# A two-layer diffusion backbone with expert rows from HBM on one core: the order of the first block's modulation tiles and routing

**Trace summary.** One profiled execution on the slowest core, in us unless ns is written; L12 is line 12 of the kernel. 1 busy time (PEld: TensorE's weight loads), 2 busy tenths in 40 slices (PEclk: granted clock), 3 DMA queues, 4 the chain that ended last, 5 costly groups with the idle time before them and its releaser, 6 DMA issues.

```text
span 2453.7 us, 22382 instructions
## 1 busy us (share of the span) xinstructions
PE 1958.4 (80%) x6922; PEld 1087.4 (44%) x6922; DVE 1635.3 (67%) x3513; ACT 836.6 (34%) x2564; POOL 899.4 (37%) x772
## 2 busy tenths in 40 slices
PE   7984989998639877788988788889986787787776
PEld 5672755674215422245543365557532232232222
DVE  0149878889993444654885675787999874644444
ACT  2422457332313222353332326542332332322222
POOL 0002445524403333343334431534354463343441
PEclk9995899999869999999999899999998999999999
DMA  9949999989939999999999996999999999999996
GB/s 397 421 176 405 372 421 421 417 335 406 395 149 396 422 421 422 421 394 408 414 421 408 422 390 260 372 420 401 417 402 415 422 417 422 417 423 421 421 422 290
DMA packets 141190, 956.70 MB, mean 390 GB/s; under 512 B 15760, under 2 KB 24080, under 8 KB 26768
## 3 DMA queue, kind: packets, MB, share of 16 engines
q0 software_dynamic: 110592, 805.36, 79.9%
q1 hardware_dynamic: 29472, 146.82, 15.1%
q10 hardware_dynamic: 1008, 3.11, 0.3%
HBM read 952.86 MB, written 2.36 MB: 389 GB/s over the span
## 4 chain that ended last, share of the span: by engine, by line
PE 33%; DMA 31%; DVE 25%; ACT 5%; issue 3%; POOL 1%; SPq 0%; DVEq 0%; ACTq 0%; POOLq 0%
DMA uv_rows<-in_peer_uv,experts 29%; PE acc L810 16%; PE pair L835 8%; DVE uv_rows L1374 8%; PE pair L845 2%; DVE arena L1291 2%; PE pair L875 2%; POOL uv_rows L703 1%; DMA wtiles<-in_w_in 1%; DVE top_i L1288 1%; DVE top_i L1297 1%; PE pair L734 1%; DVE picked L1327 1%; ACT arena L1002 1%; DVE arena L1325 1%
## 5 line engine op out<-in xcount | busy, mean ns | idle before, releaser
L810 PE MATMUL acc<-uv_rows,diag 128*128 128x512 f32 x2648 | 1256.7, 624 | 314.3 <-ACT diag L1036 301.1
L703 POOL DMA_INDIRECT uv_rows<-in_peer_uv,experts x768 | 899.2, 1171 | 1519.3 <-PE acc L810 1200.2
L1374 DVE CUSTOM_DVE_ANT_0 uv_rows<-uv_rows,h_tok 128x1024 f32<-128x1024 f32 x768 | 925.0, 1223 | 521.5 <-DMA uv_rows<-in_peer_uv,experts 517.3
L810 PEld LDWEIGHTS acc<-uv_rows,diag 128*128 128x128 f32 x2648 | 506.1, 198 | 1015.2 <-issue 538.3
L1023 ACT ACTIVATE gelu<-dots 128x2 f32<-128x2 f32 x384 | 78.1, 203 | 1042.4 <-DVE dots L1374 1041.3
L1036 ACT ACTIVATE diag<-consts,weight 128x128 f32<-128x128 f32 x662 | 227.5, 386 | 14.9 <-PE acc L810 14.5
L835 PE MATMUL pair<-wtiles,hT 128*128 128x256 f32 x912 | 210.2, 391 | 22.2 <-DMA wtiles<-in_w_in 11.0
L835 PEld LDWEIGHTS pair<-wtiles,hT 128*128 128x128 f32 x912 | 179.4, 197 | 59.4 <-issue 20.6
L1027 ACT ACTIVATE weight<-gelu,gates 128x1 f32<-128x1 f32 x768 | 184.2, 287 | 12.6
L845 PE MATMUL pair<-hT,wtiles 128*128 128x256 f32 (+1 forms) x928 | 165.9, 338 | 1.5 <-DMA sktiles<-in_sub_keys 1.5
L1360 DVE SCALAR_TENSOR_TENSOR dve_sum<-uv_rows,weight,dve_sum 128x1024 f32<-128x1024 f32 x104 | 133.5, 1284 | 45.8 <-ACT weight L1027 40.3
(11 more groups left out here) (116 smaller groups left out, 1329.4 us busy)
## 6 DMA issues: line engine op xcount, KB each, us to landing
wtiles<-in_peer_wq SPq DMA_DIRECT2D x29, 1024.0 KB, 9.1
wtiles<-in_w_mod SPq DMA_DIRECT2D x25, 1024.0 KB, 9.8
uv_rows<-in_w_mod SPq DMA_DIRECT2D x23, 1024.0 KB, 19.5
wtiles<-in_w_in SPq DMA_DIRECT2D x23, 1024.0 KB, 9.1
uv_rows<-in_peer_uv,experts POOLq DMA_INDIRECT x768, 16.7
wtiles<-in_w_out SPq DMA_DIRECT2D x12, 1024.0 KB, 12.1
uv_rows<-in_w_in SPq DMA_DIRECT2D x5, 1024.0 KB, 28.8
uv_rows<-in_w_out SPq DMA_DIRECT2D x4, 1024.0 KB, 13.3
```

The costliest lines, as they stand in the source:

```text
L703: pool.indirect_dma_start(out=uv_rows[:, slot, :, :].rearrange("p t d -> p (t d)"), out_offset=None, in_=i["peer_uv"], in_offset=bass.Indi ...
L810: last = nc.tensor.matmul(acc[:, half, :], diag[:, summed_before(n)[0] % DIAGS, :], uv_rows[:, slot, 1, half * 512:(half + 1) * 512], star ...
L1374: nc.vector.tensor_tensor_reduce(out=uv_rows[:, slot, 0, :], in0=uv_rows[:, slot, 0, :], in1=h_tok[:, q % 3, :], scale=1.0, scalar=0.0, op ...
```

**Starting point.**

| what | us |
|---|---|
| median of 3 runs | 2458.32 |
| lowest, highest | 2450.08, 2469.28 |
| the profiled execution, its own time | 2455.55 |
| its span, first to last instruction | 2453.7 |
| TensorE busy (80%) | 1958.4 |
| VectorE busy (67%) | 1635.3 |
| ScalarE busy (34%) | 836.6 |
| DMA packets moved | 956.70 MB |

**Reference program.**

```
sh1, sc1, g1, sh2, sc2, g2 = split(silu(cond) @ w_mod[l] + b_mod[l])
x = LN(ALPHA * x + g1 * TokenMix(x * (1 + sc1) + sh1))
x = LN(ALPHA * x + g2 * PEER(x * (1 + sc2) + sh2))
```

```
q = (xt @ w_q).reshape(n, 8, 2, 128)
s = einsum('nhpc,hpkc->nhpk', q, sub_keys)
top_s, top_i = top_k(s, 16)
cand = top_s[:, :, 0, :, None] + top_s[:, :, 1, None, :]
best_s, best_j = top_k(cand.reshape(n, 8, 256), 16)
gates = softmax(best_s)
a = einsum('tkd,td->tk', u_tab[experts], x)
out = einsum('tk,tkd->td', gates * gelu(a), v_tab[experts])
```

**Modification.** The list of steps and what hangs on it are altered in these places; the tables `PLACES` and `SUMMED_BY_DVE` are new throughout.

- Fewer modulation steps stand in mix 0 (`EARLY_FILL`, `LATER_FILL`); some stand behind block 0's first scores, and the last 20 steps (16 tiles, the last four parts of layer 1) between the routing steps of block 2 (`woven`).
- The scores of a head are a step of their own (`sc`). In block 0 the first scores come ahead of the second query tile, and h2's second half behind that tile; the routing follows the query tiles by two heads (`AHEAD`).
- Blocks 0 and 1 route their first two heads one by one (`SINGLE_HEADS`). The gates are a piece of their own (5), which stands behind the next `top`; GpSimd waits for the experts (`experts_ready`), ScalarE for the gates.
- Block 0 has its own scratch: scores in `h_tok` of the two other blocks, candidates and hits elsewhere in `arena`. `mix_start(1)` is woven with the rest of its routing; the wait for the routing moves from the first projection of mix 1 to its first attention step.
- The ring slots serve tiles up to query tile 4 of mix 0 (44 tiles), the last of them in the highest slots.
- The bias comes in one DMA of 1 MB, laid out by token on the host. Layer 0's cached keys and values are loaded by ScalarE after the first transposes.
- Sub-keys of heads 3 to 7 are loaded by ScalarE when a slot's scores are done, not by SyncE.
- A norm makes two passes: (z - mean) x gain, then x inverse root + offset.
- VectorE adds 35 rows of block 0 and 49 of block 3; `ADDED_AFTER` is 2.

By the new tables, VectorE has done 32 dots at the end of block 0's routing (before: 10), 104 at the first `top` of block 1 (before: 104) and 169 at the end of block 2's routing (before: 148). TensorE's sum stands at row 406 before the first attention step of mix 3 and at 422 before step 8 of it (before: 406 and 416).

```diff
-PICK_PIECES = 5
+LAST = PART_H + 3
+def parts_of(q):
+    return [(0, 1), (1, 2), (2, 4), (4, 6), (6, 8)] if q in SINGLE_HEADS else [(0, 2), (2, 4), (4, 6), (6, 8)]
+def gates_of(q, h):
+    return [("pick", q, n, LAST) for n, (lo, hi) in enumerate(parts_of(q)) if hi == h]
...
 def head_steps(q, h):
-    part = h // PART_H
-    ends = [("pick", q, part, piece) for piece in range(PART_H, PICK_PIECES)]
-    return [("top", q, h), ("pick", q, part, h % PART_H)] + ends * (h % PART_H == PART_H - 1)
+    part, lo, hi = part_of(q, h)
+    ends = [("pick", q, part, piece) for piece in range(PART_H, LAST)]
+    return [("top", q, h)] + gates_of(q, h) + [("pick", q, part, h - lo)] + ends * (h == hi - 1)
...
+EARLY_FILL = {"qkT": 1, "att": 1, "four": 1}
+LATER_FILL = {("outp", 0, 3): 2, ("ln1", 0, 0): 1, ("ln1", 0, 1): 1, ("ln1", 0, 2): 1, ("h2", 0, 0): 2, ("wq", 0, 0): 1,
+              ("sc", 0, 0): 4, ("wq", 0, 2): 1, ("wq", 0, 3): 1, ("wq", 0, 4): 1, ("wq", 0, 5): 1, ("wq", 0, 6): 1, ("wq", 0, 7): 1}
+AHEAD = 2
+def first_queries():
+    steps = query_steps(0, AHEAD)
+    steps.insert(steps.index(("wq", 0, 2)), ("h2", 0, 1))
+    steps.insert(steps.index(("wq", 0, 1)), steps.pop(steps.index(("sc", 0, 0))))
+    return steps
...
+    s += woven(queries[last + 1:], mix_start(1))
+    s += beside(0, mix_middle(1) + mix_end(1) + query_steps(1))
-    s += beside(1, route_steps(2) + fill + mix_start(2))
+    s += beside(1, woven(route_steps(2), fill) + mix_start(2))
...
-    return (n - 1) % (WSLOTS + EARLY_SLOTS)
+    return (n - 1 - EARLY_TILES) % (WSLOTS + EARLY_SLOTS)
...
                     sp.wait_ge(ln_done, ln_before(step))
-                    for row in range(4):
-                        at = ROWS_MAX_DIFF - row
-                        to = bias[row % 2 * GRID_W:(row % 2 + 1) * GRID_W, row // 2]
-                        sp.dma_start(to.rearrange("p h (j c) -> p h j c", j=4), i["rpb"][l, :, :, at:at + 4, :]).then_inc(bias_landed, 16)
+                    sp.dma_start(rows[:, :], i["rpb"][l]).then_inc(bias_landed, 16)
...
-                    if k % PER_PART == 0:
-                        pool.wait_ge(route_ready, PICK[(q, k // PER_PART)])
+                    part, first_head, _ = part_of(q, k // TOPK)
+                    if k == first_head * TOPK:
+                        pool.wait_ge(experts_ready, PICK[(q, part)])
...
                 elif part == 2:
+                    dve.wait_ge(ln_rows_landed, 32 * ROW_LOADS[("ln1" if which == 1 else "ln2", q)][0])
+                    link(nc.vector.scalar_tensor_tensor(out=z, in0=z, scalar=mean_var[:, 0:1], in1=ln_rows[:, 0, :],
+                                                        op0=ALU.subtract, op1=ALU.mult))
+                else:
                     dve.wait_ge(root_ready, ROOTS[("ln1" if which == 1 else "ln2", q)])
                     link(nc.vector.reciprocal(rroot[:, 0:1], root[:, 0:1]))
-                    link(nc.vector.tensor_scalar(z, z, mean_var[:, 0:1], rroot[:, 0:1], ALU.subtract, ALU.mult))
...
+                    nc.vector.scalar_tensor_tensor(out=x, in0=z, scalar=rroot[:, 0:1], in1=ln_rows[:, 1, :],
+                                                   op0=ALU.mult, op1=ALU.add).then_inc(ln_done, 1)
```

More of the change, by code:

```diff
@@ L143, in head_steps, with query_steps, woven @@
 def head_steps(q, h):
-    part = h // PART_H
-    ends = [("pick", q, part, piece) for piece in range(PART_H, PICK_PIECES)]
-    return [("top", q, h), ("pick", q, part, h % PART_H)] + ends * (h % PART_H == PART_H - 1)
-def query_steps(m):
+    part, lo, hi = part_of(q, h)
+    ends = [("pick", q, part, piece) for piece in range(PART_H, LAST)]
+    return [("top", q, h)] + gates_of(q, h) + [("pick", q, part, h - lo)] + ends * (h == hi - 1)
+def query_steps(m, ahead=0):
     q = BLOCKS[m][0]
     steps = []
[L154 to L158, removed]
+    for n in range(R_H + 1 + ahead):
+        if n < R_H:
+            steps += in_halves("wq", m, n)
+        if 1 <= n <= R_H:
+            steps += [("sc", m, n - 1)]
+        if n > ahead:
+            steps += head_steps(q, n - 1 - ahead)
+    return steps + gates_of(q, R_H)
+def woven(a, b):
+    out, done = [], 0
+    for k, step in enumerate(a):
+        until = len(b) * (k + 1) // len(a)
+        out += [step] + b[done:until]
+        done = until
+    return out
 def route_steps(q):
-    return [s for h in range(R_H) for s in head_steps(q, h)]
+    return [s for h in range(R_H) for s in head_steps(q, h)] + gates_of(q, R_H)
 def beside(q, steps):
@@ L191, in build_schedule @@
     fill += [t for part in range(6) for t in modulation_steps(1, part)]
[L192 to L197, removed]
[L199 removed]
+    s += filled_in(mix_start(0) + mix_middle(0), fill, EARLY_FILL)
+    queries = first_queries()
+    last = queries.index(("sc", 0, R_H - 1))
+    for step in mix_end(0)[:-1] + queries[:last + 1]:
+        s.append(step)
+        for _ in range(LATER_FILL.get(step, 0)):
+            s.append(fill.pop(0))
+    s += woven(queries[last + 1:], mix_start(1))
+    s += beside(0, mix_middle(1) + mix_end(1) + query_steps(1))
+    s += beside(1, woven(route_steps(2), fill) + mix_start(2))
     s += beside(2, mix_middle(2) + mix_end(2) + query_steps(2))
@@ L302, in routes_before @@
 def routes_before(step):
-    return sum(s[0] == "pick" and s[3] == PICK_PIECES - 1 for s in SCHEDULE[:SCHEDULE.index(step)])
+    return sum(s[0] == "pick" and s[3] == LAST for s in SCHEDULE[:SCHEDULE.index(step)])
 PLACES = {
@@ L435, in tile_arrival, with sk_arrival @@
     slot = slot_of(n)
-    return slot, 16 * sum(2 if k[0] == "wq" else 1 for k, v in TILES.items() if slot_of(v) == slot and v <= n)
+    return slot, 16 * sum(slot_of(v) == slot and v <= n for v in TILES.values())
+def sk_arrival(m, n):
+    return 16 * (m * len(range(n % SK_SLOTS, R_H, SK_SLOTS)) + n // SK_SLOTS + 1)
 CONST = {}
```

229 lines of the change are left out of this document (126 added, 103 removed), and 57 rows, old and new, of the table PLACES.

**Predicted.** The DMA engines were taken as the bound, so only their idle time, some 125 us, could be won. Terms -12 + 5 - 32 - 10 - 3 - 1 = -53 took 2455.6 to 2403 us, forecast 2380 to 2430, outer range 2360 to 2445.

**Effect.** New time over old: 0.9532, so faster.

| | us |
|---|---|
| before, median of 4 runs | 2456.45 (2450.08 to 2469.28) |
| after, median of 4 runs | 2341.64 (2339.30 to 2349.73) |
| ratio, 95% interval | 0.9532 (0.9487 to 0.9577) |
| the profiled execution after, its own time | 2342.3 |
| its span | 2340.5 |

The change is 113 to 115 us faster. I had forecast 53, with 2360 as the low end.

The account below looks back on a forecast made before the run.

Parts of the forecast that it names:

- the three gaps: Inner stretches where the DMA stands partly idle: 130 to 180 us (31.5 idle), 517 to 737 (48), 1500 to 1540 (25.6).
- routing of blocks 1 and 2: Block 1's first top to block 2's routing end: woven tiles and more rows cut idle DMA from 48 to 16 us, -32.
- first gap: 130 to 180 us, ahead of the first gather: idle DMA shrinks from 31.5 to about 19 us, -12, bounds -2 and -22.
- mix 3: Its attention, 1500 to 1540 us: the new table frees 16 rows instead of 10 in steps 0 to 8, -10.
- block 0's routing: Routing beside its rows: TensorE's table stands at row 10, DMA has 15 us of work in 25, +5.
- bias: Two position bias loads: one transfer each instead of four avoids lost DMA rate, -3, bounds 0 and -8.
- norm: In the tail, the last norm has two passes instead of three, -1.
- the four steps: Way to the first gather: fewer modulation steps 10, norm 5.2, h2 to scores 7.1, one-head routing 8.3; 30.6 us in all.
- All three gaps close to their bounds: Rival: the gaps gain 22, 45 and 25 us, with bias and norm -96, giving 2360; chance 0.14.
- TensorE's order: Rival in block 2's routing: modulation steps wait for rows copied by ScalarE, ten waits cost 68 us, giving 2471; chance 0.10.
- Only the first block: Rival: the routing stage and mix 3 gain nothing, -11 in all, giving 2445; chance 0.18.
- One of my signs: Routing stage: the forecast is wrong if GpSimd there still waits some 150 us for TensorE.

Follow-up runs that it names:

- e1: Changed kernel with the 16 modulation tiles of layer 1's last four parts behind block 2's routing again, not between its steps: 2384.65 us, ratio to before 0.9687.
- e7: Changed kernel with those 16 tiles behind block 2's routing again and rows held there at the progress of the kernel before: 2394.65 us, ratio 0.9744.
- c0: Changed kernel with nothing edited, run again as the yardstick: 2346.89 us (six runs).
- e5: Changed kernel with rows held at the progress of the kernel before from block 2's third top to its routing's end, tiles still woven: 2358.26 us, ratio 0.9581.
- b0: Kernel before with nothing edited, taken again for a second profile: 2453.14 us, ratio 0.9990.
- f3: Kernel before with the one-DMA bias alone: 2440.32 us, ratio 0.9932.

**Why the prediction was wrong.**

The direction and the places were right: the three gaps, the stage's length and the kind of work that fills them. What failed is the step from each gap to its term. The largest is the routing of blocks 1 and 2: "with waits", 16 of its 235 us were to stay idle, and 9 were lost by rate, in place of 59 (by the share it had counted 48). The first gap closed by 26 us and not 12, mix 3's by 19 and not 10. Outside the three gaps the sum had +1, and 18 us were won there.

| term | forecast | lost by rate, before to after | price when undone |
|---|---|---|---|
| first gap | -12 | 35 to 9 | nine steps 12 to 17, first head alone 16 |
| block 0's routing | +5 | 10 to 6 | not tried |
| routing of blocks 1 and 2 | -32 | 59 to 9 | tiles 38 to 43, rows 11 to 17, both 52 |
| from there to mix 3 | 0 | 18 to 7 | not tried but for the bias |
| mix 3 | -10 | 27 to 8 | 22 to 27 |
| bias | -3 | in the stretches above | 4 (13 to 17 in the kernel before) |
| norm | -1 | in the stretches above | 7 (0 to 5 in the kernel before) |
| sum | -53 | 181 to 68, all stretches | -113 measured |

**First gap.** The way to the first gather was forecast 30.6 us shorter, to 147. In five profiles with block 0's old order it went out at 168.3 to 177.8 (the middle one 172.4), in nine with the new one at 140.1 to 150.0 (the middle one 143.3), 29.1 us sooner by the middle ones, so the sum of the four steps held. Between the two profiles of the result it comes 37.7 us sooner: the second to fourth step gave 5.7, 5.9 and 8.3 (forecast 5.2, 7.1 and 8.3; in the 7.1, 142.69 to 146.84 is 4.15 and not 4.3), the first 17.8 in place of 10 (block 0's norm has its root's input at 116.0, not 133.8). What failed is what was then taken for the idle DMA: some 19 us, from 130 until the gather near 147 has its effect. The windows after:

```profile
130.00:135.00 5.00, 5.00 (x76) 2.96 (x68) 4.10 (x20) 2.54 (x9) 0.00 (x0) 1.00 0.88 357
135.00:140.00 5.00, 5.00 (x47) 5.00 (x47) 4.51 (x16) 1.10 (x5) 0.00 (x0) 1.00 0.02 7
140.00:145.00 5.00, 5.00 (x48) 5.00 (x47) 0.00 (x0) 1.93 (x5) 3.89 (x4) 1.00 0.62 195
145.00:150.00 5.00, 5.00 (x53) 4.29 (x52) 3.45 (x16) 0.90 (x4) 3.84 (x4) 1.00 1.01 410
```

The tiles run on to about 134 us, the gather goes out at 140, and between them some 9 us are lost. So the gap shrank by 26 us, not 12. My bound was -22.

**+5 in block 0's routing.** It did not come: 180 to 467 us stands at a share of 1.01, and by rate the stage lost 6 us in place of 10. TensorE took the extra rows (263 of 287 us busy, 92%), where I had feared 95%.

**Routing of blocks 1 and 2.** Nearly each number was right: a stage of 235 us (467.05 to 701.64 = 234.6), VectorE's 228 us (217.1 busy), 65 to 73 gathers (66). "16 stay idle", taken "with waits", failed: the share is 0.99. The waits of the engines did not become idle time of the DMA here. A reason may be that issues run ahead, by the landing times of the stage (gathers, median us from issue to landing):

```profile
uv_rows<-in_peer_uv,experts POOLq DMA_INDIRECT x66, 14.1
```

14.1 us are about six units of 2.4 us, so the queue spans a wait of several us. That is argued; no run changed the depth of the ring.

**Mix 3.** I counted by TensorE's rows in the table (6 more) and then took 10 of the 15 us. The gathers are what fills a gap: 19 in place of 10 in steps 0 to 8. VectorE adds five rows there in either kernel, which the table of TensorE's rows does not show, so the increase is TensorE's (21 matmul records on `acc` in these windows before, 50 after). Why more gathers went out than the table's 6 is open.

**Bias and norm.** The bias was priced by rate alone (3), near what it is in the changed kernel. The norm's term held one norm, the last, and that was right: the last norm took 3.96 us from the root's input on before and 2.86 after. The sum put the other eleven at nothing but for the first gap, where 0.8 stood and the profiles have 1.4 (4.43 to 3.07). With all of them undone the changed kernel is 7 us slower.

**The rivals.** "All three gaps close to their bounds" (0.14) is what happened: its bounds for the gaps add up to 92 us, and they closed by 95. Its 2360 was still 18 too long because of what lies outside them: "between them the DMA is full" was true of the share (1.01) and not of the rate, and there 11 us were won on the way to mix 3, where it had 3 for the bias, and 4 in block 0's routing, where it had none. "TensorE's order" did not come: the woven column steps waited 0.1 us, and it is the tiles put behind the routing that wait for copied rows, 14.1 us in e1. "Only the first block" falls with e7. One of my signs was a bad one: GpSimd waits 159.8 us for TensorE in the stage and nothing is lost.

**What to carry to other kernels.**

Where a transfer engine is the bound, price a gap by the bytes it lacks (length times what the rate lacks to the full rate), look for such lacks where the busy share is full as well, and take a gap as nearly closed once as many bytes as it holds can be asked for in it; this forecast took a part off each of the three gaps, and each closed to 8 or 9 us. Count what fills a gap by the transfers issued in it, not by one engine's share of the work that frees their slots. Prices of parts depend on what stands around them: the same bias load cost 4 us in the changed kernel and 13 to 17 in the kernel before.

**What was not expected of the hardware.**

**The clock of the first 140 us differs between kernels that do the same work up to there**, and so does the first gather, by up to 10 us. The window from 70 to 90 us of c0 (columns as above):

```profile
70.00:90.00 20.00, 18.62 (x179) 12.37 (x179) 4.97 (x19) 10.65 (x45) 0.00 (x0) 0.91 1.02 418
```

TensorE's first query tile in c0's timeline:

```profile
125.65 3.82 PE L908 MATMUL pair<-hT,uv_rows 128*128 128x128 f32 x32
```

The same window of e5, whose work is the same up to there:

```profile
70.00:90.00 20.00, 18.54 (x127) 12.00 (x127) 2.86 (x11) 9.71 (x37) 0.00 (x0) 0.66 1.02 422
```

And the same tile in e5:

```profile
131.77 6.67 PE L908 MATMUL pair<-hT,uv_rows 128*128 128x128 f32 x32
```

The granted clock is 0.91 in one window and 0.66 in the other at nearly the same busy time, in which 179 and 127 matmuls went through. In e5 it stands at 0.50, the lower level (1.2 GHz), from 75 to 85 us, after 5 us in which TensorE was busy for 3.54. The same 32 matmuls of the query tile took 3.82 us at a clock of 1.00 (2.4 GHz) and 6.67 at 0.55; the first gathers went out at 141.0 and 150.0. The kernels with nothing edited repeat themselves: 0.91 and a gather at 140.1 to 141.0 in three profiles of the changed kernel, 0.74 and 177.1 to 177.8 in two of the kernel before. Edited copies of the kernel before had 0.83 to 1.00 there and gathers at 168.3 to 172.4. So a part of the 37.7 us between the two profiles' first gathers may be the clock's and not the change's. How much, and what decides the clock, is open.

**Beside the second bias load in runs of 1 KB the whole core's DMA fell** from 420 to as little as 241 GB/s (b0), for some 25 us and at a full DMA share, and its four issues held SyncE's queue for 9.5 us where the one of f3 takes 0.43.
